# Where the squares of the first norm are added and where the filter's sine chains stand

## The edit

VectorE adds the squares of both halves, where TensorE summed those of the first; the first half's mean is now two matmuls behind the first two modulation tiles. ScalarE's first square no longer stands behind the landing of the constants, and its warm-up of the square root stands between the halves. Both sine chains (`dve_hidden`) now stand behind the last normalisation, with the lambda work and the first turn between them, and both sines of ScalarE ahead of the second half's rows. The steps of `pe_quad` behind which the modulation tiles, the turns and the second layer's product stand are others.

```diff
-QUAD_ADA, QUAD_TURN, QUAD_HIDDEN = (2, 5, 8, 11), (7, 13), 4
+QUAD_ADA, QUAD_TURN, QUAD_HIDDEN = (1, 3, 6, 8), (5, 10), 9
...
-    def pe_first_sum(self, k):
-        self.pe.wait_ge(*self.at("sq", "x0", 0, k))
-        self.pe.matmul(self.M[0][:, self.half(0)], self.c["mean_all"], self.tmp[:, k % 2, self.half(0)], start=(k == 0), stop=(k == KT - 1)).then_inc(...)
-    def pe_first_pooled(self):
+    def pe_first_pooled(self, s):
...
+        if s:
+            pe.wait_ge(*self.at("root", "x0", 0))
+        pe.wait_ge(*self.at("pooled", "x0", s, KT - 2))
+        pe.matmul(bank, self.c["mean_all"], self.sq_sum[:, self.half(s)], start=True, stop=False)
+        pe.wait_ge(*self.at("sq", "x0", s, KT - 1))
+        pe.matmul(bank, self.c["mean_all"], self.tmp[:, (KT - 1) % 2, self.half(s)], start=False, stop=True).then_inc(...)
...
         pe.wait_ge(*self.landed("const_a"))
-        for k in range(KT):
-            self.pe_first_sum(k)
-        self.pe_tiles(5)
-        self.pe_first_pooled()
+        self.pe_tiles(2)
+        self.pe_first_pooled(0)
+        self.pe_tiles(3)
+        self.pe_first_pooled(1)
         self.pe_turn(0, 0)
...
     def act_front(self):
         act = self.act
-        act.wait_ge(*self.landed("const_a"))
-        act.activation(self.stat[:, 38:39], self.c["eps"], ACT.Sqrt, bias=self.c["zero"])
         act.wait_ge(*self.at("cond_silu"))
         for s in range(2):
             act.wait_ge(*self.landed(("x", "ctx")[s]))
             for k in range(KT):
                 if k >= 2:
-                    act.wait_ge(*(self.at("pooled", "x0", max(1, k - 2)) if s else self.at("summed", "x0", 0, k - 2)))
+                    act.wait_ge(*self.at("pooled", "x0", s, max(1, k - 2)))
                 act.activation(self.tmp[:, k % 2, self.half(s)], self.x[:, k, self.half(s)], ACT.Square).then_inc(...)
-            if s:
+            if s == 0:
+                act.wait_ge(*self.landed("const_a"))
+                act.activation(self.stat[:, 38:39], self.c["eps"], ACT.Sqrt, bias=self.c["zero"])
+            else:
+                act.wait_ge(*self.at("summed", "x0", 0, KT - 1))
+                self.act_cross_root("x0", 0)
                 self.act_tiles(4, split=False)
-            act.wait_ge(*self.at("summed", "x0", s, KT - 1))
-            self.act_cross_root("x0", s)
-        self.act_hidden(0, 0)
+                act.wait_ge(*self.at("summed", "x0", 1, KT - 1))
+                self.act_cross_root("x0", 1)
         self.act_tiles(4, split=False)
...
             if k == KT // 2:
                 self.act_tiles(4, split=False)
+                self.act_hidden(0, 0)
                 self.act_hidden(0, 1)
...
-    def dve_sums(self):
+    def dve_sums(self, s):
...
     def dve_front(self):
         v = self.dve
-        self.dve_hidden(0, 0)
+        self.dve_sums(0)
+        self.dve_sums(1)
         self.dve_cross_rstd("x0", 0)
-        self.dve_sums()
         self.dve_cross_rstd("x0", 1)
...
         self.dve_normed(4, 8)
-        self.dve_hidden(0, 1)
+        v.wait_ge(*self.at("h", 0, 3))
+        self.dve_hidden(0, 0)
         v.wait_ge(*self.landed("const_a"))
         for l in range(DEPTH):
             self.dve_lambda(l)
         self.dve_turned(0, 1)
+        self.dve_hidden(0, 1)
         self.dve_turned(0, 3)
         self.dve_mod_half(1)
```

More of the change, by code:

```diff
@@ L624, in pe_pooled @@
         self.pe.matmul(bank, self.c["mean_all"], self.tmp[:, (KT - 1) % 2, 0:n], start=False, stop=True).then_inc(*self.mark("pe_sum", "summed", stage, KT - 1))
-    def pe_first_sum(self, k):
-        self.pe.wait_ge(*self.at("sq", "x0", 0, k))
-        self.pe.matmul(self.M[0][:, self.half(0)], self.c["mean_all"], self.tmp[:, k % 2, self.half(0)], start=(k == 0), stop=(k == KT - 1)).then_inc(*self.mark("pe_sum", "summed", "x0", 0, k))
-    def pe_first_pooled(self):
[L633 to L638, removed]
+    def pe_first_pooled(self, s):
+        pe, bank = self.pe, self.M[0][:, self.half(s)]
+        if s:
[3 more added lines that the diff above has]
+        pe.wait_ge(*self.at("sq", "x0", s, KT - 1))
+        pe.matmul(bank, self.c["mean_all"], self.tmp[:, (KT - 1) % 2, self.half(s)], start=False, stop=True).then_inc(*self.mark("pe_sum", "summed", "x0", s, KT - 1))
     def hid(self, l):
@@ L1912, in dve_kern @@
             m.then_inc(*self.mark("dve_filter", "kern", l, part))
-    def dve_sums(self):
-        v, acc = self.dve, self.sq_sum[:, self.half(1)]
-        v.wait_ge(*self.at("sq", "x0", 1, 0))
+    def dve_sums(self, s):
+        v, acc = self.dve, self.sq_sum[:, self.half(s)]
+        v.wait_ge(*self.at("sq", "x0", s, 0))
         for k in range(1, KT - 1):
-            v.wait_ge(*self.at("sq", "x0", 1, k))
+            v.wait_ge(*self.at("sq", "x0", s, k))
             if k > 1:
-                v.wait_ge(*self.at("pooled", "x0", k - 1))
-            v.tensor_tensor(acc, self.tmp[:, 0, self.half(1)] if k == 1 else acc, self.tmp[:, k % 2, self.half(1)], ALU.add).then_inc(*self.mark("dve_sum", "pooled", "x0", k))
+                v.wait_ge(*self.at("pooled", "x0", s, k - 1))
+            v.tensor_tensor(acc, self.tmp[:, 0, self.half(s)] if k == 1 else acc, self.tmp[:, k % 2, self.half(s)], ALU.add).then_inc(*self.mark("dve_sum", "pooled", "x0", s, k))
     def dve_normed(self, a, b):
```

## What the kernel has to compute

```python
def rms_norm(x, g):
    xf = x.astype(jnp.float32)
    y = xf * lax.rsqrt(jnp.mean(xf * xf, axis=-1, keepdims=True) + EPS)
    return (y * g.astype(jnp.float32)).astype(x.dtype)

def modulation(cond, w, b):
    m = jax.nn.silu(cond) @ w + b
    return jnp.split(m, 3, axis=-1)
...
    hid = jnp.sin(freq[0].astype(f32) * (z @ w1.astype(f32) + b1.astype(f32)))
    hid = jnp.sin(freq[1].astype(f32) * (hid @ w2.astype(f32) + b2.astype(f32)))
    h = (hid @ w3.astype(f32)).reshape(L, 2, HY_WIDTH)
```

## Where the time went without the edit

| | |
|---|---|
| median of three runs | 1457.24 us (1455.94 to 1457.35) |
| profiled execution | 1457.11 us, span 1455.8 us |
| TensorE busy | 1390.5 us, 96% |
| VectorE busy | 922.0 us, 63% |
| ScalarE busy | 684.7 us, 47% |
| GpSimd busy | 32.7 us, 2% |
| chain that ended last | TensorE 86%, VectorE 8%, ScalarE 3%, DMA 1% |
| DMA from 12 to 34 us | 410 GB/s |

### Profiler output for the unedited kernel

How to read it: one execution, slowest core, us unless ns; L and a number is a source line. 1 busy time by engine, 2 the same in 40 slices (tenths; PEclk the granted TensorE clock), 3 DMA queues, 4 the chain that set the end, 5 groups by cost and what they waited for, 6 DMA issues and landing times.

```text
span 1455.8 us, 21302 instructions
## 1 busy us (share of the span) xinstructions
PE 1390.5 (96%) x8556; PEld 1182.1 (81%) x8556; DVE 922.0 (63%) x1625; ACT 684.7 (47%) x1182; POOL 32.7 (2%) x42
## 2 busy tenths in 40 slices
PE   5999999999999999989999999998999999999998
PEld 2676668777888888659879899996988998888998
DVE  5545764676533344488776778557667767888546
ACT  5433544224322222454455454465656756666434
POOL 0000000000000000100000000010000002000000
PEclk9999999999999999999999999999999999999999
DMA  9331443144323222522234355553643345555552
GB/s 368 133 101 49 151 149 115 44 145 162 107 88 112 90 87 87 191 105 88 73 116 145 102 197 191 190 184 97 200 148 109 102 145 167 198 188 194 194 175 73
DMA packets 57795, 202.37 MB, mean 139 GB/s; under 512 B 6272, under 2 KB 9536, under 8 KB 57696
## 3 DMA queue, kind: packets, MB, share of 16 engines
q1 hardware_dynamic: 55568, 194.01, 39.3%
q0 software_dynamic: 1760, 6.25, 1.3%
q10 hardware_dynamic: 368, 0.74, 0.1%
HBM read 199.93 MB, written 1.05 MB: 138 GB/s over the span
## 4 chain that ended last, share of the span: by engine, by line
PE 86%; DVE 8%; ACT 3%; DMA 1%; issue 1%; ACTq 0%; SPq 0%; DVEq 0%
PE gemm_bank L415 17%; PE gemm_bank L417 17%; PE gemm_bank L416 17%; PE misc_bank L415 5%; PE misc_bank L416 5%; PE misc_bank L417 5%; PE misc_bank L426 3%; PE gemm_bank L426 3%; PE misc_bank L427 1%; PE gemm_bank L427 1%; DVE wlo L1716 1%; PE misc_bank L862 1%; PE misc_bank L821 1%; PE gemm_bank L504 1%; PE misc_bank L847 1%
## 5 line engine op out<-in xcount | busy, mean ns | idle before, releaser
L1716 DVE TENSOR_TENSOR wlo<-raw,whi 128x1024 fp32r<-128x1024 f32 x316 | 383.2, 1224 | 77.5 <-ACT whi L1206 73.7
L1206 ACT ACTIVATE whi<-raw 128x1024 fp32r<-128x1024 f32 x316 | 332.7, 1055 | 174.0 <-PE gemm_bank L417 104.2
L415 PE MATMUL gemm_bank<-halves,wlo 128*128 128x256 f32 (+1 forms) x1152 | 374.6, 325 | 22.1 <-DVE halves L2178 5.9
L417 PE MATMUL gemm_bank<-halves,whi 128*128 128x256 f32 (+1 forms) x1152 | 359.0, 312 | 0.0
L416 PE MATMUL gemm_bank<-halves,whi 128*128 128x256 f32 (+1 forms) x1152 | 359.0, 312 | 0.0
L415 PEld LDWEIGHTS gemm_bank<-halves,wlo 128*128 128x128 f32 x1152 | 221.4, 192 | 48.0 <-issue 22.4
L417 PEld LDWEIGHTS gemm_bank<-halves,whi 128*128 128x128 f32 x1152 | 221.7, 192 | 12.1
L416 PEld LDWEIGHTS gemm_bank<-halves,whi 128*128 128x128 f32 x1152 | 221.9, 193 | 11.2 <-issue 0.7
L415 PE MATMUL gemm_bank<-arena_r,wlo 128*128 128x256 f32 (+1 forms) x408 | 133.2, 326 | 1.5 <-issue 1.0
L417 PE MATMUL gemm_bank<-arena_r,whi 128*128 128x256 f32 (+1 forms) x408 | 132.5, 325 | 0.0
L416 PE MATMUL gemm_bank<-arena_r,whi 128*128 128x256 f32 (+1 forms) x408 | 132.5, 325 | 0.0
(11 more groups left out here) (408 smaller groups left out, 2215.7 us busy)
## 6 DMA issues: line engine op xcount, KB each, us to landing
raw<-in_stream SPq DMA_DIRECT2D x348, 512.0 KB, 3.4
arena<-in_stream SPq DMA_DIRECT2D x16, 512.0 KB, 11.8
x<-in_x SPq DMA_DIRECT2D x1, 1024.0 KB, 6.4
x<-in_ctx SPq DMA_DIRECT2D x1, 1024.0 KB, 9.9
y<-in_hy_decay POOLq DMA_DIRECT2D x2, 512.0 KB, 4.6
arena<-in_gm_ws POOLq DMA_DIRECT2D x2, 512.0 KB, 6.6
const_b<-in_const_b POOLq DMA_DIRECT2D x1, 763.0 KB, 6.8
y<-in_hy_w POOLq DMA_DIRECT2D x2, 256.0 KB, 4.1
```

The costliest lines, as they stand in the source:

```text
L415: mm(out, w_lo, r_hi, start=first, stop=False)
L417: return mm(out, w_hi, r_hi, start=False, stop=last)
L1206: act.activation(self.whi[:, t % SPLIT, :], self.raw_tile(t), ACT.Copy).then_inc(*self.mark("tile_hi", "tile_hi", t))
L1716: dve.tensor_tensor(self.wlo[:, t % SPLIT, :], self.raw_tile(t), self.whi[:, t % SPLIT, :].bitcast(F32), ALU.subtract).then_inc(*self.mark ...
```

## Expected

A relay between the engines was taken to bound the first 65 us. The 3.1 us gained in front are eaten by the wait, and the clock costs 2 to 3 us: 1459.0 us, range 1455.6 to 1461.3.

## Measured

The edit hardly moved the run time (+0.19%).

The changed kernel takes 1460.28 us (median of 20 runs, 1456.17 to 1465.37), the kernel before 1457.32 us in the same comparison. The ratio is 1.0019, with a 95% interval of 1.0010 to 1.0028: 3.0 us slower by the medians. In the profiled execution (1458.45 us) the block's first matmul comes 1.92 us earlier than before, and the filter's tap product behind the block 3.49 us later: 68.10 us instead of 64.61.

A forecast was written before the change was run, and what follows sets the result against it.

The forecast's parts named there:

- The stations that it named: Times around the block: last normalisation over near 36.6 us, second sine 46.6, rows 48.7, second half 53.3.
- The gain in the front: Ahead of the second half's mean: TensorE's 3.07 us idle goes, block's first matmul moves up by about 3.1 us.
- The wait at the second turn: TensorE reaches the second modulation half's turn near 43.6 us and waits some 5.6 us for ScalarE's rows.
- The clock: The new gap ahead of the second turn drops TensorE to 1.2 GHz again, costing 2 to 3 us.
- The sum: Block's second half starts near 53.3 us, as before, the 3.1 us eaten; the clock costs 2 to 3 us.
- The other side: Clock stays at 2.4 GHz through the gap, second chain starts at 41.8 us: about 1455.5 us; faster had chance 0.10.

## Review

### Why the prediction was right

The forecast was no clear change, leaning to slower, at 1459.0 us with 1455.6 to 1461.3 as its range; measured were 1460.28 us against 1457.32, 0.19% slower (0.10% to 0.28%). The stations that it named are those that the traces show; nearly every one came later than forecast, so the number does not come from errors that cancelled; it lies 1.3 us too low.

**The main cause.** The change came out 3.0 us slower because ScalarE copies the second modulation half's rows behind the second sine, its table load and two exponentials, and the change put two sine chains of VectorE ahead of that sine. The rows were copied at 50.35 us although their tiles were through at 43.2 us, and TensorE stood 5.45 us ahead of the turn that needs them. With this copy alone moved between the two sines, the kernel took 1454.90 us (0.9978 of before, 0.9964 to 0.9991) instead of 1460.28 us, and the block's second half started at 50.30 us instead of 57.13.

**The gain in the front: right in kind, too large.** It was forecast that the idle 3.07 us ahead of the second half's mean would go and the block would start 3.1 us earlier. The wait went, but the block started only 1.92 us earlier (28.10 us instead of 30.02). The term that was mis-sized is the work in front of that mean. Without the 16 matmuls that had summed the first half, TensorE idled 4.48 us until 13.01 us, and then ran slowly: the two pairs of the first mean took 1.22 and 1.06 us, the same pairs at 20 us 0.70 and 0.59. Three modulation tiles stood behind them, so the second mean started at 19.95 us, although VectorE's sums for it were over at 17.57 us and ScalarE had read the first mean by 18.68.

A second limit the forecast did not count: the block also needs the eighth modulation tile. With the same front, two other profiled executions (the copy moved, the gap filled) started the second mean at 18.91 and 19.29 us; the eighth tile's matmuls then waited for its landing until 21.77 us, and the block began at 27.54 us in both, 2.48 us earlier than before. In these traces that landing, and not the mean, held the block, so the 3.1 us were out of reach.

**The wait at the second turn: right.** It was put at some 5.6 us, from the first chain, the lambda work and the second chain in a row; it was 5.45 us. Every station came later than forecast: the second sine at 48.42 us instead of 46.6, the copy at 50.35 instead of 48.7. The second layer's product, now behind step 9, ended at 44.7 us and not near 43, and VectorE idled 1.80 us for it. Of these 1.7 us, 1.2 are the smaller gain in front; the other 0.5 are the steps between, which took 16.6 us from the block's first matmul to the end of that product where the forecast's own stations give 16.1.

**The clock: right.** It was forecast that the new gap would drop TensorE to 1.2 GHz and cost 2 to 3 us. The granted clock fell within the gap of 5.45 us (0.71 from 48 to 50 us) and was 0.50 from 50 to 54 us. With 23 matmuls of no use put into the gap it stayed at 1.00, and the way from the turn to the filter's tap product, the first matmul behind the block, took 14.93 us instead of 17.03: 2.10 us.

The Trainium skill ("TensorE: Matmul & The Clock Gate", Part 1, The HAM clock gate) says that an idle TensorE is gated to half its clock and gets the full one after sustained work. The trace agrees: 0.50 behind the gap of 5.45 us, and 1.00 through the shorter wait of 2.28 us in the kernel with the copy moved.

**The sum.** The forecast had the block's second half at its old time plus 2 to 3 us for the clock. These terms give 1459.2 to 1460.2 us from the 1457.24 before, so the 1459.0 it named lies just under its own sum. Measured, the second half started 3.92 us later than before (57.13 us instead of 53.21): 2.10 are the clock, and most of the rest is the copy, 1.65 us later than forecast (50.35 instead of 48.7). The steps behind it, with no stall left in them, gave back 0.43: 3.49 us at the tap product. That the medians differ by 3.0 us, so near to this, is in part chance, since the profiled execution itself ended only 1.3 us later than the one before.

**The parts against each other.** With both sine chains put back and the rest of the change kept, the kernel took 1454.64 us (0.9979 of before); with the chains and tiles moved but the first norm as before, 1465.11 us (1.0045). So the new sums did not cost time, and moving the chains without the copy did. Over the five changed kernels the start of the tap product and the median move the same way, each against the kernel before: -2.92 and -2.49 us with the copy moved, -2.41 and -2.75 with the chains put back, +0.49 and +0.52 with the gap filled, +3.49 and +2.96 for the change itself, +5.35 and +7.72 with the chains and tiles moved alone. But the chains' old place also costs the front: with the first chain back ahead of the sums, they started at 12.10 us instead of 8.42 and the block at 29.75 us, nearly its old time. What the change wanted, an early block, needs the first chain out of the front; it lost by what it then put ahead of the copy. Chains put back (1454.64 us) and copy moved (1454.90 us) came out alike.

**The other side.** It was said that the time could come out faster if the clock held through the gap. It did not hold. Even where it was made to hold, with the 23 matmuls, the kernel took 1457.91 us, no different from before (0.9983 to 1.0009): the wait takes what the front gives.

### What to carry to other kernels

When work is put off into another stage, look at what stands behind it in the program order of each engine that it passes: here the deferred sines delayed a copy that did not depend on them, and one line's place was worth 5.4 us by the medians. An engine's gap has a second price if it is TensorE's, the time at half clock that follows it; 5.45 us of waiting cost 2.10 us more. And matmuls that look like spare work early in a kernel may be what brings TensorE to its rate: in the two traces with the 16 summing matmuls the clock first rose at 13.7 and 12.7 us, in the four without them between 15.7 and 18.1 us.

### What the runs showed of the hardware

The column of the granted clock needs care at the start of a kernel. It prints 1.00 for every stretch from 12 to 18 us of the changed kernel, but the packed trace holds no clock event that early: its first one is the rise to full clock at 18.1 us, and a stretch without an event is printed as 1.00. The durations of single matmuls show what the rate was: 634 to 796 ns for 128x256 before 18.1 us, 379 to 483 ns from 19.95 us on; 1030 to 1062 ns for a modulation tile's matmuls before, 592 to 617 ns after. In each of the six traces the durations drop at the first event. Tile view after, matmuls of 128x256 (shortest, median and longest in ns, first and last start):

```profile
L632 PE MATMUL misc_bank<-sq_sum,const_a x4: 379/558/796, 16.1 to 20.3; 128*128 128x256 f32 x4
```

The runs of one and the same program spread with the mean granted clock of the execution: the changed kernel took 1456.17 to 1458.45 us where the clock was 0.988 or more, 1459.32 to 1461.31 us at 0.985, and 1462.45 to 1465.37 us at 0.981 or 0.982. That spread is larger than the effect of the change, and only the medians and the local times in the trace separate the two. Runs with a mean granted clock of 0.985 or less are 17 of 26 in the two kernels in which TensorE idled 5.45 us (the change, and the chains and tiles moved alone), and 8 of 63 in the four others (the kernel before and the other three variants). The fall behind that gap lowers the mean itself, but the profiled execution of the change has it and still has 0.988. So the low runs of the change hold more or longer falls than its one profile shows, and why such runs came more often with the gap stays open.
